# A ninth tile in the ring of gathered expert rows, and a smaller descriptor reserve

**Profiler page.** How to read it: one execution, slowest core, us unless ns; L and a number is a source line. 1 busy time by engine, 2 the same in 40 slices (tenths; PEclk the granted TensorE clock), 3 DMA queues, 4 the chain that set the end, 5 groups by cost and what they waited for, 6 DMA issues and landing times. The chain is left out here.

```text
span 2389.9 us, 24800 instructions
## 1 busy us (share of the span) xinstructions
PE 2140.0 (90%) x8551; PEld 1392.6 (58%) x8551; DVE 1506.0 (63%) x2989; ACT 993.5 (42%) x2304; POOL 918.4 (38%) x680
## 2 busy tenths in 40 slices
PE   7999888998998777786999889899999988888999
PEld 4787676555554323332665444565666667757887
DVE  5758456698895677755678876666776764442111
ACT  3215534434333222222544578445343345445443
POOL 3532003343334433343333534333343315205887
PEclk9998899999999999999999999999999999999999
DMA  7720045999999999999999999999999953103454
GB/s 271 265 109 1 1 187 224 381 408 404 408 403 387 416 420 421 420 418 421 373 391 374 419 401 344 397 394 386 420 420 419 419 211 141 53 1 107 179 191 159
DMA packets 111080, 726.74 MB, mean 304 GB/s; under 512 B 12519, under 2 KB 13546, under 8 KB 29802
## 3 DMA queue, kind: packets, MB, share of 16 engines
q0 software_dynamic: 74800, 540.59, 55.6%
q1 hardware_dynamic: 35520, 184.43, 20.3%
q10 hardware_dynamic: 634, 0.14, 0.0%
HBM read 716.45 MB, written 8.66 MB: 303 GB/s over the span
## 5 line engine op out<-in xcount | busy, mean ns | idle before, releaser
L1386 PE MATMUL ps<-uv_ring_a,expert_diag_a 128*128 128x512 f32 x1920 | 891.5, 609 | 141.1 <-ACT expert_diag_a L1362 122.6
L1151 POOL DMA_INDIRECT uv_ring_a<-in_peer_uv_dram,expert_idx x512 | 583.9, 1140 | 945.2 <-PE ps L1386 908.8
L1303 DVE CUSTOM_DVE_ANT_0 uv_ring_a<-uv_ring_a,x_rows 128x1024 f32<-128x1024 f32 x512 | 620.7, 1220 | 169.2 <-DMA uv_ring_a<-in_peer_uv_dram,expert_idx 168.2
L1386 PEld LDWEIGHTS ps<-uv_ring_a,expert_diag_a 128*128 128x128 f32 x1920 | 359.3, 193 | 580.9 <-issue 352.6
L1347 ACT ACTIVATE expert_gelu_a<-expert_dot_a 128x2 f32<-128x2 f32 x256 | 52.2, 204 | 783.3 <-DVE expert_dot_a L1303 783.1
L1476 POOL TENSOR_TENSOR w_low_b<-w_raw,w_high_b 128x1024 fp32r<-128x1024 f32 x96 | 229.2, 2392 | 236.2 <-ACT w_high_b L1468 185.6
L1476 DVE TENSOR_TENSOR w_low_a<-w_raw,w_high_a 128x1024 fp32r<-128x1024 f32 x142 | 173.5, 1223 | 187.3 <-ACT w_high_a L1468 186.8
L1468 ACT CAST w_high_a<-w_raw 128x1024 fp32r<-128x1024 f32 x146 | 151.0, 1038 | 90.9 <-PE ps L1489 71.5
L1362 ACT ACTIVATE expert_diag_a<-ident,expert_weight_a 128x128 f32<-128x128 f32 x480 | 168.7, 395 | 0.6 <-ACT expert_weight_a L1353 0.6
L1468 ACT CAST w_high_b<-w_raw 128x1024 fp32r<-128x1024 f32 x98 | 102.8, 1053 | 108.3 <-PE ps L1489 77.4
L1353 ACT ACTIVATE expert_weight_a<-expert_gelu_a,expert_gate 128x1 f32<-128x1 f32 x512 | 122.8, 286 | 8.9
(11 more groups left out here) (469 smaller groups left out, 3478.7 us busy)
## 6 DMA issues: line engine op xcount, KB each, us to landing
w_raw<-in_w_gu_dram SPq DMA_DIRECT2D x44, 1024.0 KB, 7.1
w_raw<-in_w_in_dram SPq DMA_DIRECT2D x24, 1024.0 KB, 5.3
w_raw<-in_w_down_dram SPq DMA_DIRECT2D x22, 1024.0 KB, 6.8
w_raw<-in_w_out_dram SPq DMA_DIRECT2D x16, 1024.0 KB, 7.6
w_raw<-in_w_peer_q_dram SPq DMA_DIRECT2D x16, 1024.0 KB, 9.1
in_raw<-in_w_in_dram SPq DMA_DIRECT2D x20, 512.0 KB, 6.6
uv_ring_a<-in_peer_uv_dram,expert_idx POOLq DMA_INDIRECT x512, 12.5
swab<-in_w_ada_dram SPq DMA_DIRECT2D x13, 512.0 KB, 6.8
```

Of the source, the lines that this page charges most:

```text
L1151: pool.indirect_dma_start(out=self.ring[:, n % self.RING, :], out_offset=None, in_=K.uv, in_offset=bass.IndirectOffsetOnAxis(ap=K.idx[self ...
L1303: dve.tensor_tensor_reduce(u, u, self.h[b][:, :], 1.0, 0.0, ALU.mult, ALU.add, self.a[:, s:s + 1]).then_inc(self.s_dot, 1)
L1386: ins = nc.tensor.matmul(self.bank(half), self.diag[q % self.DIAGS][:, :], self.ring[:, n % self.RING, D + 512 * half:D + 512 * half + 512 ...
```

**Timings so far.**

| | before |
|---|---|
| median time of 3 runs | 2392.97 us (2391.09 to 2401.68) |
| span of the profiled execution, the only time that is on record for it | 2389.9 us |
| TensorE busy | 2140.0 us (90%) |
| VectorE busy | 1506.0 us (63%) |
| ScalarE busy | 993.5 us (42%) |
| GpSimd busy | 918.4 us (38%) |
| bytes moved by DMA | 726.74 MB, 304 GB/s on average |
| of these on the queue of GpSimd's DMAs | 540.59 MB, 74800 packets |

**Task.**

```python
def peer_mixer(h, w_q, keys_1, keys_2, u_tab, v_tab):
    ...
    experts = (e1 * PEER_N_KEYS + e2).reshape(t, PEER_HEADS * PEER_TOPK)
    gates = jax.nn.softmax(sc, axis=-1).reshape(t, PEER_HEADS * PEER_TOPK)
    ...
    def expert_block(args):
        hb, eb, gb = args
        a = jax.nn.gelu(jnp.einsum('td,ted->te', hb, u_tab[eb]).astype(jnp.float32), approximate=False)
        w = (gb * a).astype(hb.dtype)
        return jnp.einsum('te,ted->td', w, v_tab[eb])
    ...
```

**Change tried.** The ring gets nine tiles in place of eight, so that a gather waits for the use of the tile of nine gathers earlier, and its place in GpSimd's program is one step earlier. A tile takes 8 KB on each partition.

```diff
@@ stage_first
         half.place(c1, x[0:nb], False)
-        g = Gather(K, c1, list(range(TB)), x, 0.0, 2.6, (6, 7), 8, 4, 3)
+        g = Gather(K, c1, list(range(TB)), x, 0.0, 2.6, (6, 7), 9, 4, 3)
         W, plan, un = Weights(K, c1, 0, 2, half.tile_us), Plan(), half.mix
@@ kernel
-    nc = _bacc.Bacc("TRN2", target_bir_lowering=False, num_devices=1)
+    nc = _bacc.Bacc("TRN2", target_bir_lowering=False, num_devices=1, dynamic_dma_scratch_size=4096)
```

**Outcome.** Run time went down by 0.62%.

Five runs of the changed kernel have a median of 2378.77 us (2375.89 to 2383.23); beside 2395.73 us for the kernel before (five runs too) the ratio is 0.9938, 95% interval 0.992 to 0.9956. By that ratio the kernel is 14.8 us faster (0.0062 x 2395); the two medians by themselves differ by 17.0 us. Both are more than the 10 us forecast, and the time is inside the range of 2368 to 2396 us. Where this text gives a gain in us, it goes by the ratio unless it says otherwise.

The account below looks back on a forecast made before the run. The DMA engines were taken to set the pace for most of the gather. Deep holes 10 us, plus some 3 us from shallow ones, less 3 us that TensorE swallows, made 10 us less: 2383 us, range 2368 to 2396 us.

Parts of the forecast that it names:

- The saturated stretch gives nothing: From 840 to 960 us, DMA share 1.01 at 420 GB/s: a deeper ring wins nothing there.
- Four deep holes at 2.5 us, 10 us: DMA share dips at 1150 to 1170, 1590 and 1620 us: one more gather under way wins 2.5 us each, 10 us.
- Some 3 us from the shallow ones: Shallower dips of the DMA share during the gather: the ninth tile wins some 3 us there.
- Less 3 us that TensorE swallows: Where TensorE is busy throughout, it can't take at once what DMA gains: 3 us taken off the gain.
- I add nothing: Smaller descriptor reserve: issuing a gather takes GpSimd 938 ns, far below 2.5 us, so no cost is added.
- The feared case: Reserve too small for nine gathers, GpSimd waits, 512 gathers lose 0.1 us each: 2444 us; slower by over 0.5%: 0.08.
- What follows moves with it: The work after the gather is unchanged and moves forward with the gather's gain.

**Why the time came out near the prediction, and where its reasons missed.**

**The main cause.** The ninth tile made the kernel 14.8 us faster (2378.77 us, ratio 0.9938, interval 0.992 to 0.9956) because VectorE, which takes the rows first, ran dry less often: its wait for gathered rows fell from 168.2 to 150.7 us. With the smaller descriptor reserve alone and eight tiles the kernel stood at 2391.79 us beside 2394.02 us (ratio 0.9998), so the ring did it, and as far as the runs show the reserve only made room. With seven tiles it took 2423.67 us, and VectorE's wait was 212.9 us. With the ninth tile and the earlier issue, but only eight gathers under way, the first row block was no shorter than before (387.6 us beside 382.9 us).

**The saturated stretch gives nothing: right.** The prediction said that a deeper ring wins nothing where the DMA engines are full. From 840 to 960 us they moved 420 GB/s with seven, eight and nine tiles, and from gather 128 to gather 304, mostly full queue, eight traces (of the two kernels and of six variants) take 503.9 us on average where eight gathers are under way and 503.2 us where nine are. With nine, a gather landed a median of 13.5 us after its issue, not 12.5 us, so the extra one waited in the queue.

**"Four deep holes at 2.5 us, 10 us": wrong, and this is the step that failed.** The prediction took each stretch in which the DMA engines idle for time that one more gather wins, 2.5 us each, and looked where the DMA share was lowest: 1150 to 1170 us (0.80, 0.75), 1590 us (0.76) and 1620 us (0.78). These four slices of 10 us are three holes, the first two being one, and a slice from 1520 us (0.75) was left out. The hole was filled: from 1140 to 1180 us the kernels with eight gathers under way there move 338 to 349 GB/s and those with nine 363 to 376 GB/s, on average about one gather of 1 MB more. Time was not gained. The part from gather 128 to gather 304, around this hole, is 0.7 us shorter with nine on average; in the changed kernel each dot product around the hole is 9.9 us earlier, by a lead that it already had. From gather 400 to 432, across the other two, they take 114.1 to 115.2 us with eight and 114.8 to 115.2 us with nine. The reason is in VectorE's waits: after 1139 us the kernel before waits for no row until 1303 us, and before that the DMA engines had idled once more (share 0.92 from 1250 us). That a head start won at the hole was lost there is how this is read; no run separates it. Such a hole is idle time of an engine that at that point nobody waits for; TensorE was busy 10.00 of 10 us from 1160 to 1170 us.

**"Some 3 us from the shallow ones": mis-sized, and this is where the gain was.** The prediction's own count was 28 us of idle DMA time over the gather, of which its four slices hold 9; the other 19 us it priced at 3 without giving a reason. The first row block, where the DMA share of a 10 us slice fell below 0.92 only three times, gave 8.6 us by the averages of the traces. The steps were as the prediction priced a single one, at most about 2.5 us: the lead of the changed kernel's dot products over those of before grows by 2.6, 1.4, 1.4 and 2.6 us near gathers 18, 61, 86 and 112. When the ring had been full (share 0.87 from 430 us, 0.91 from 570 us, 0.92 from 650 us), rows were then used faster than they landed, the landed ones ran out, and VectorE waited: 0.75 and 2.14 us at 470 us, 2.08 us at 598 us, 1.32 us at 673 us. With nine tiles most of these waits went. The DMA share hid how much was missing: from 400 to 800 us it was 0.99, but 400 GB/s were moved before and 411 GB/s after, beside 420 GB/s where the queue was always full. The last 208 gathers gave another 6.5 us, at similar short waits, such as 1.71 us at 1303 us; this wait was still there (1.7 and 2.1 us) in both traces with nine gathers under way in the first row block alone, and at most 0.8 us in the three with nine after that block. The times of these kernels agree with such a split, though not sharply: with nine under way in the first row block alone the kernel took 2387.61 us (ratio 0.9984) with a second wait instruction ahead of every later gather and 2383.54 us (0.9957) with hardly any, with nine after the first block alone 2388.95 us (0.9981). Each ratio is nearer to 1 than the change's 0.9938, but the interval of the second (0.9942 to 0.9972) overlaps the change's. So the times place the gain to some 4 us, no better, and the split of 8.6 and 6.5 us rests on the traces.

**"Less 3 us that TensorE swallows": right in kind, mis-sized.** Of the deep holes' 10 us nothing arrived, where the prediction took off 3. So it took a small part off a term that should have been nought, and left a term of 3 us that should have been some 15. The two errors partly cancelled, by luck: 10 us forecast, 14.8 us measured. The sum was near, but the account behind it was not.

**"I add nothing" for the smaller reserve: right as far as measured.** The median issue of a gather is 938 ns with 16 KB and eight tiles and with 4 KB and nine. The feared case, GpSimd waiting for room in the reserve and 2444 us, did not come. The Trainium skill, "DMA: Bandwidth & Descriptors", section "The descriptor swizzle", counts 9 read and 9 write descriptors per engine for a 1 MiB transfer to 128 partitions, and its section "Terms" gives 16 bytes for one. An estimate by that page: nine gathers need 9 x 9 x 16 = 1296 bytes for each engine and side, under 4 KB, if an engine has the 4 KB of a partition to itself. The equal times don't contradict it; how the reserve is divided, and how near to full it came, no run here shows.

**What follows moves with it: right.** After the last product of the gather the kernel takes 452.0 us before and 450.8 us after.

**What to carry to other kernels.**

Price a deeper ring by the consumer's waits for data outside the saturated stretches, one by one, not by the idle time of the DMA engines: a dip in the traffic is worth something only if the consumer then waits for what it would have brought, and many short waits of 1 to 2 us can be worth more than a few deep dips. Read the bytes moved beside the DMA share: a share of 0.99 here went with a rate 5% below that of the full queue. Space can come from the reserve of the dynamic DMAs, if the kernel with the small reserve and the old ring is timed once by itself. The return shrank here: from seven tiles to eight 30 us, from eight to nine 14.8 us.

**What the runs showed that was not expected.**

- A step of the ring's depth is felt as a lead that is won in jumps: 2.6 us at gathers 17 to 20, 9.7 us by gather 128, then kept between 9.6 and 10.2 us over more than 170 gathers up to gather 304, saturated stretch and deep hole alike.
- The descriptor reserve of 4 KB costs nothing measurable with 512 gathers of 128 rows of 8 KB and eight tiles: ratio 0.9998, interval 0.9981 to 1.0016.
- A second semaphore wait ahead of each of 384 gathers on GpSimd, already met when it is reached, has no cost that was seen: ratio 0.9938, interval 0.9916 to 0.996, beside the change's 0.9938. The intervals leave room for some 7 us.
- Traces of kernels with equally many gathers under way drift apart by up to 5 us over a part of the gather, so a difference of that size between two single traces proves nothing; here it took eight traces to place 15 us.
